# Sums of both layer norms over tiles in four column groups of 32, and eight banks for the up projection

**Profile.** The page is one execution under the profiler, slowest core; times in us unless marked ns, Lnnn a source line. Parts: engine busy times, 40 slices in busy tenths (PEclk is TensorE's granted clock), DMA queues, the critical chain, the costliest instruction groups (busy, mean ns, idle before and its releaser), DMA issues.

```text
span 593.3 us, 11442 instructions; the slowest of 8 cores (585.9 to 593.3 us)
## 1 busy us (share of the span) xinstructions
PE 569.7 (96%) x4243; PEld 494.2 (83%) x4243; DVE 232.0 (39%) x653; ACT 120.0 (20%) x356; POOL 34.9 (6%) x40
## 2 busy tenths in 40 slices
PE   5999999999999999999999999899999999999993
PEld 3679768676779996777988889899899999999992
DVE  0036136554577840110055655661415723331013
ACT  1021222112212211202113222252015211111002
POOL 3002121221020000000100000000000000000001
PEclk9999998899999999999999999999989888888997
DMA  8732027212031235142597221247986888788861
GB/s 215 270 125 103 12 100 201 66 36 55 0 90 37 72 104 136 38 134 64 144 263 189 72 72 36 72 131 212 292 250 224 249 254 254 264 261 246 262 200 36
DMA packets 39542, 86.66 MB, mean 146 GB/s; under 512 B 15508, under 2 KB 20148, under 8 KB 39040
## 3 DMA queue, kind: packets, MB, share of 16 engines
q1 hardware_dynamic: 39488, 85.94, 47.8%
HBM read 81.00 MB, written 8.35 MB: 151 GB/s over the span
## 4 chain that ended last, share of the span: by engine, by line
PE 87%; DVE 7%; issue 2%; DMA 2%; ACT 1%; DVEq 0%; ACTq 0%; SPq 0%
PE bank L550 27%; PE bank L1023 15%; PE bank L1036 7%; PE bank L856 5%; PE bank L570 5%; PE bank L543 4%; PE bank L1000 3%; PE bank L741 1%; PE bank L628 1%; PE bank L602 1%; DVE inverse L1491 1%; PE bank L639 1%; DVE product L1488 1%; PE bank L725 1%; PE bank L992 1%
## 5 line engine op out<-in xcount | busy, mean ns | idle before, releaser
L550 PE MATMUL bank<-x,ring 128*128 128x343 f32 (+6 forms) x576 | 154.9, 425 | 0.0
L550 PEld LDWEIGHTS bank<-x,ring 128*128 128x128 f32 x576 | 103.2, 193 | 45.9 <-issue 4.8
L1023 PE MATMUL bank<-h,ring 128*128 128x131 f32 x608 | 78.4, 299 | 0.0
L1023 PEld LDWEIGHTS bank<-h,ring 128*128 128x128 f32 x608 | 78.3, 214 | 0.0
L543 PE MATMUL bank<-ring,x 128*128 128x128 f32 (+1 forms) x400 | 47.7, 281 | 0.8 <-ACT vals L1113 0.6
L543 PEld LDWEIGHTS bank<-ring,x 128*128 128x128 f32 x400 | 46.9, 195 | 1.7 <-issue 1.5
L1036 PE MATMUL bank<-hid,ring 128*128 128x131 f32 x352 | 44.3, 288 | 0.0
L1036 PEld LDWEIGHTS bank<-hid,ring 128*128 128x128 f32 x352 | 43.6, 203 | 0.0
L856 PE MATMUL bank<-late_x,ring 128*128 128x131 f32 x320 | 43.4, 285 | 0.0
L856 PEld LDWEIGHTS bank<-late_x,ring 128*128 128x128 f32 x320 | 39.0, 193 | 1.4
L570 PE MATMUL bank<-x,ring 128*128 128x343 f32 x96 | 30.9, 487 | 6.2 <-DMA x<-in_xT 6.2
(11 more groups left out here) (282 smaller groups left out, 670.5 us busy)
## 6 DMA issues: line engine op xcount, KB each, us to landing
ring<-in_wu SPq DMA_DIRECT2D x115, 512.0 KB, 4.7
ring<-in_wu SPq DMA_DIRECT2D x16, 384.0 KB, 4.7
x<-in_xT SPq DMA_DIRECT2D x4, 514.5 KB, 7.6
x<-in_xT SPq DMA_DIRECT2D x2, 1029.0 KB, 13.3
out_shift<-in_cache SPq DMA_DIRECT2D x2, 1022.0 KB, 7.5
inverted<-inverse SPq DMA_DIRECT2D x1, 1024.0 KB, 3.8
rows<-vals SPq DMA_DIRECT2D x1, 896.0 KB, 6.8
by<-rows SPq DMA_DIRECT2D x4, 224.0 KB
```

The source lines that it names most:

```text
L550: ins = nc.tensor.matmul(bank[:, 0:n], weights(u, k), src, start=k == 0, stop=k == KT - 1)
L1023: ins = nc.tensor.matmul(bank[:, 0:n], weights(u, k), src[:, k, :], start=k == 0, stop=k == KT - 1)
```

**Timings so far.**

| | before |
|---|---|
| time, median of 2 runs | 597.46 us |
| profiled execution: its time | 594.83 us |
| profiled execution: span of the slowest core (core 6) | 593.3 us |
| spans of the 8 cores | 585.9 to 593.3 us |
| mean granted TensorE clock of core 6 | 0.943 |
| busy: PE, PEld | 569.7 us (96%), 494.2 us (83%) |
| busy: DVE, ACT, POOL | 232.0, 120.0, 34.9 us |

**Task.**

```python
h = layer_norm(alpha * x + Mix(x), ln1_g, ln1_b)      # norm 1
up = h @ w_up                                         # 1024 x 5632
a, gate = up[..., :D_FF], up[..., D_FF:]
f = (gelu(causal_dwconv3(a) + b) * gate) @ w_down     # 2816 x 1024
y = layer_norm(alpha * h + f, ln2_g, ln2_b)           # norm 2

def layer_norm(x, g, b):
    mu = mean(x); var = mean(square(x - mu))
    return (x - mu) * rsqrt(var + 1e-5) * g + b
```

**Modification.** The sums over tiles go by fours. `quad_sums` multiplies tile k with 32 columns of `inv` and writes the result to partitions 32·(k mod 4) to 32·(k mod 4)+31 of a bank, so that four tiles go to four column groups. VectorE copies the bank to `quads`, and one product with `joins` (1/32 everywhere) adds the four groups and spreads the sum to all partitions. Of mean 1 tiles 0 to 5 go this way, of variance 1 tiles 0 to 7, of mean 2 tiles 0 to 5 and of variance 2 tiles 0 to 6. The other tiles keep a full product. The places move: the six of mean 1 stand behind the seventh mix unit, the six of mean 2 behind the seventh tile of down, joined in the first unit of the eighth. The up units take eight banks in turn and no longer six; the two further banks (2 and 4) are those of the sums, so units 6 and 7 wait for `raw_taken` and `var_ready`.

```diff
-UP_BANKS = 6
+UP_BANKS = 8
...
-            return banks[(s % 2, 1 - s % 2, 3, 5, 6, 7)[i % UP_BANKS]]
+            return banks[(s % 2, 1 - s % 2, 3, 5, 6, 7, 2, 4)[i % UP_BANKS]]
...
-            def mean_product(ln, n, k):
-            def variance_products(n):
-            def last_squares_summed(part):
...
+            def quad_sums(bank, src, ks, last):
+                for k in ks:
+                    q = k % 4
+                    ins = nc.tensor.matmul(banks[bank][block_of(q), 0:LATE], inv[:, 0:Q], src[:, k, :], start=k < 4, stop=k + 4 > last)
+                if ks[-1] == last:
+                    ins.then_inc(quads_summed, 1)
+            def quads_joined(bank, n, stop):
+                pe.wait_ge(quads_taken, n + 1)
+                return nc.tensor.matmul(banks[bank][:, 0:LATE], joins[:], quads[:, n, :], start=True, stop=stop)
+            def tile_sum(bank, src, k, start, stop):
+                return nc.tensor.matmul(banks[bank][:, 0:LATE], inv[:], src[:, k, :], start=start, stop=stop)
+            def first_mean_quads():
+                pe.wait_ge(inv_ready, 1)
+                pe.wait_ge(hp_ready, CENTRE_TILES)
+                quad_sums(2, hp, (0, 1, 2, 3), 5)
+                quad_sums(2, hp, (4, 5), 5)
+            def first_squares_summed():
+                for ks in ((0, 1, 2, 3), (4, 5, 6, 7)):
+                    pe.wait_ge(ln_sq, ks[-1] // LN_TILES + 1)
+                    quad_sums(4, sq, ks, KT - 1)
+            def centre_quads():
+                pe.wait_ge(hp_ready, KT + CENTRE_TILES)
+                quad_sums(2, hp, (0, 1, 2, 3), 5)
+                quad_sums(2, hp, (4, 5), 5)
+            def last_squares_summed():
+                for ks in ((0, 1, 2, 3), (4, 5, 6)):
+                    pe.wait_ge(ln_sq, LN_PARTS + (2 if ks[0] == 0 else 4))
+                    quad_sums(4, sq, ks, KT - 2)
...
-                if f:
-                    mean_product(0, LATE, f - 1)
+                if f == KT - 2:
+                    first_mean_quads()
...
+                elif i == 6:
+                    pe.wait_ge(raw_taken, 1)
+                elif i == 7:
+                    pe.wait_ge(var_ready, 1)
...
-                        if k == KT - 1:
-                            mean_product(0, LATE, KT - 1)
+                        if k == KT - 2:
+                            quads_joined(2, 0, False)
+                            tile_sum(2, hp, KT - 2, False, False)
+                        elif k == KT - 1:
+                            tile_sum(2, hp, KT - 1, False, True).then_inc(mean_done, 1)
...
+                    if i == 2 and k == 3:
+                        quads_joined(4, 1, True).then_inc(var_done, 1)
...
                 if i == 1:
-                    variance_products(LATE)
+                    first_squares_summed()
...
+                        if f == KT - 1 and k == 3:
+                            quads_joined(2, 2, True).then_inc(centre_summed, 1)
...
                     if f == KT - 1 and n == 0:
-                        mean_product(1, LATE, KT - 2)
+                        pe.wait_ge(hp_ready, 2 * KT - 1)
+                        tile_sum(3, hp, KT - 2, True, False)
                     elif f == KT - 1 and n == 1:
-                        for part in range(len(LAST_PARTS) - 1):
-                            last_squares_summed(part)
-                if 0 < f < KT - 1:
-                    mean_product(1, LATE, f - 1)
-            mean_product(1, LATE, KT - 1)
-            last_squares_summed(len(LAST_PARTS) - 1)
+                        last_squares_summed()
+                if f == KT - 2:
+                    centre_quads()
+            pe.wait_ge(hp_ready, 2 * KT)
+            tile_sum(3, hp, KT - 1, False, True).then_inc(mean_done, 1)
+            quads_joined(4, 3, False)
+            pe.wait_ge(ln_sq, LN_PARTS + len(LAST_PARTS))
+            tile_sum(4, sq, KT - 1, False, True).then_inc(var_done, 1)
...
+            def quads_copied(bank, n):
+                dve.wait_ge(quads_summed, n + 1)
+                nc.vector.tensor_copy(quads[:, n, :], banks[bank][:, 0:LATE]).then_inc(quads_taken, 1)
```

More of the change, by code:

```diff
@@ L240, in build @@
         with ExitStack() as late:
-            inv = held(late, "inv", [P, P])
+            inv, joins, quads = held(late, "inv", [P, P]), held(late, "joins", [P, P]), held(late, "quads", [P, 4, LATE])
             hc, centre, off, off_sq = held(late, "hc", [P, KT, LATE]), *(held(late, n, [P, LATE]) for n in ("centre", "off", "off_sq"))
@@ L297, in build @@
         centre_summed, off_ready, shifted, affine_v = (sem(n) for n in ("centre_summed", "off_ready", "shifted", "affine_v"))
+        quads_summed, quads_taken = sem("quads_summed"), sem("quads_taken")
         stored = sem("stored")
@@ L951, in _ @@
             gate_products("turned")
-            def mean_product(ln, n, k):
[L954 to L962, removed]
-                if k == KT - 1:
-                    ins.then_inc(mean_done, 1)
@@ L1739, in _ @@
                                                ALU.add).then_inc(hp_ready, 1)
+                if f == KT - 2:
+                    quads_copied(2, 0)
             def norm(m):
@@ L1751, in norm @@
                 raw_evicted(1)
+                quads_copied(4, 1)
                 dve.wait_ge(var_done, 1)
@@ L1833, in _ @@
                 if f == KT - 2:
+                    quads_copied(2, 2)
                     dve.wait_ge(centre_summed, 1)
@@ L1837, in _ @@
                         centred_part(part)
+                    quads_copied(4, 3)
             centred_part(len(LAST_PARTS) - 1)
@@ L1922, in _ @@
             pool.wait_ge(odn_ready, 1)
+            nc.gpsimd.memset(joins[:], 1.0 / Q)
             nc.gpsimd.memset(inv[:], 1.0 / D_MODEL).then_inc(inv_ready, 1)
```

**Outcome.** New time over old: 0.9959, so close to no change.

| | before | after |
|---|---|---|
| median time | 597.91 us (38 runs) | 595.14 us (39 runs) |
| ratio after / before, 95% interval | | 0.9959 (0.9942 to 0.9976) |
| profiled execution: its time | 594.83 us | 592.09 us |
| profiled execution: span of the slowest core | 593.3 us | 590.6 us |
| mean granted TensorE clock of that core | 0.943 | 0.947 |

The change saves 0.41%, which is 2.45 us of 597.91 (1.4 to 3.5 us).

The account below looks back on a forecast made before the run. TensorE, busy without a gap from the second mix unit to the last down tile, bounds the kernel: 6.4 - 2.4 - 0.7 = 3.3 us saved, less 0.2 us waiting; 597.46 - 3.1 = 594.4 us, range 592.6 to 597.0 us.

Parts of the forecast that it names:

- TensorE holds the end from mix to down, and its time counts one to one: From second mix unit to last down tile TensorE is busy without a gap; every product taken away should shorten the kernel.
- Eight sets of two to four products at 0.30 us, 2.4 us: In the sums, 27 products of 32 columns run side by side in eight sets, 0.30 us each, 2.4 us.
- Three joins on the path, 0.7 us; the fourth in the gap before the last square: In the sums, three joins on the path add 0.7 us; the fourth falls into the gap before the last square.
- 0.2 us of waiting for the last squares: At norm 2, TensorE may wait 0.2 us for squares, as centring starts about 1.5 us later against down's products.
- Two more banks bring nothing: In the up units, two more banks should bring nothing, since TensorE waits for no bank.
- The strongest other way, 599 us if the sets don't overlap: In the sums, 27 products stay 27, three joins and late squares add time: about 599 us, far inside 2%.

**Why the prediction was right, and the term that it left out.**

The forecast was 594.4 us, 3.1 us saved; measured were 595.14 us and a ratio of 0.9959 (0.9942 to 0.9976), 2.45 us saved. The main cause is the one named: four products of 32 columns in different column groups run side by side, so the 27 products that change their form cost 2.5 us in the chain of waits instead of the 6.4 us (1.5 + 1.8 + 1.5 + 1.6 in the four sums) that they took before. Shown by repetition: 216 more such products made the kernel 13.1 us longer than the kernel before when spread over four column groups, 47.2 us when all went to one group, and 47.0 us as full products.

Point by point:

- **TensorE holds the end from mix to down, and its time counts one to one.** Right where it was tested. 216 extra full products and 216 in four groups differed by 34.2 us in the chain and by 33.9 us of span, at a granted clock of 0.99. But at that clock the changed kernel also waited more, 0.9 us a core on average for weights and for VectorE, against 0.2 us in the kernel before with eight banks.
- **Eight sets of two to four products at 0.30 us, 2.4 us.** Right in the sum, 2.53 us, and partly by luck in its making: in a long run a set takes 0.22 to 0.24 us, and what was left out is the way in, about 0.1 us at each of the four places.
- **Three joins on the path, 0.7 us; the fourth in the gap before the last square.** Right: 0.66 us, and the fourth stands in that gap.
- **0.2 us of waiting for the last squares.** Not there: the last sums followed the down products without a gap. By chance this allowance covered part of the term that was left out.
- **What was left out: the way back to full products.** This is the term that was mis-sized, at zero. Behind each of the four places the next full weight load starts 0.20 to 0.25 us late (four full products take 1.10 us there and 0.90 elsewhere), 0.8 us in all. With it the sum is 6.4 - 2.5 - 0.7 - 0.8 = 2.4 us, against 2.45 measured. At a granted clock near 1.0, where a full product costs 0.225 us, it is 6.1 - 2.4 - 0.7 - 0.8 = 2.2 us. Against the kernel before with eight banks the changed one was 1.7 us (standard error 0.3) shorter there, and more waits in its trace, 0.7 us a core, account for the rest in size. The Trainium skill says in "TensorEngine Tiling (Array Packing)", section Tiling Modes, Key Properties, that changing the tiling mode drains TensorE; the traces agree, at 0.2 us for each way back and about 0.1 us for each way in (eight products took 0.58 us behind full ones, 0.45 behind their like). The trace of the kernel before had shown such a gap already, 0.17 us ahead of the narrow products of line 832.
- **Two more banks bring nothing.** Right at the clock of the first measurement, wrong at a granted clock near 1.0. With six banks in turn, unit 13 of up takes the bank of unit 7, which VectorE empties. In the profiled execution of the changed kernel in the first measurement that bank was free 0.6 to 1.5 us ahead of unit 13 on all eight cores, so six banks would have done. Near 1.0 TensorE is faster and VectorE is not: the new sums with six banks left TensorE standing 1.4 us on all eight cores, and saved 0.8 us instead of the 2.2 us with eight. About half of this wait isn't made by the sums. The trace of the kernel before with eight banks and nothing else gives 0.7 us for six banks, and that kernel measured 0.5 us below the kernel before (standard error 0.24; ratio 0.9994, 0.9981 to 1.0007). The other half is the change's: four up products now stand ahead of the join, so the up products that follow the variance have 0.9 us less to do before the normalised units begin. The kernel with six banks was not run at the clock of the first measurement.
- **The strongest other way, 599 us if the sets don't overlap.** Its premise is what the kernel with all extra products in one column group shows, 0.226 us each. The change doesn't meet it, because each four go to four groups.

The Trainium skill, "TensorE: Matmul & The Clock Gate", section Why this matters for your kernels, advises for products with fewer than 128 weight columns to place each output at its own 32 partitions, so that each lands in its own column group; its example of three gave a factor of 2.38. Here four gave 3.8 to 3.9 in a long run and sixes 3.0, but only 27 x 0.225 / (2.4 + 0.8) = 1.9 in the kernel, where each place has six to eight products between full ones and not every set is full.

What stays open: whether the granted clock answers to the change in the first measurement. In the two traces the stretch from mix to down had nearly the same length (156.20 and 155.95 us) at a clock about 0.01 lower after, but the two executions differ by chance by as much. The sum of 2.4 us beside the 2.45 us of the ratio speaks for little of it, but the interval is 1.4 to 3.5 us. Open too is why the changed kernel waited more for weights and for VectorE at a clock near 1.0.

**What to carry to other kernels.**

Products with few weight columns are only cheaper when neighbours go to different column groups; check that in a trace by repeating them, not by the length of their weight load. Fill the sets, since a set of two costs as much as one of four. Put as many of them as possible in one place: each place costs about 0.3 us to enter and leave, as much as the work of five of them. And when a shorter step lets one engine start earlier against another, look whether the buffers between the two still suffice, also at a higher clock than that of your trace: the spare 0.6 us of one measurement was a wait of 1.4 us in another.

**What the runs showed of the hardware.**

- The same kernel before took 597.91 us in the first measurement, with a mean granted TensorE clock of 0.943 to 0.959 on its cores, and 575.56 us on the last chip, with a clock near 0.993: 3.7%, nine times what the change is worth. From mix to down the cores took 156.20 us on average in the first; the kernel with eight banks alone took 140.96 us in the last.
- A full product with 131 moving columns took 0.22 us in the join and 0.225 in a long row; one of 32 weight columns 0.226 when its neighbours use the same group, and 0.059 when they use the three others. In sixes, by four and two, it took 0.075. The weight load of 32 columns took 0.11 us against 0.19 and had no part in it.
- The way from products of 32 columns back to full ones held the next weight load for 0.20 to 0.21 us where the granted clock was 1.00, and for 0.24 to 0.25 us where it was 0.81.
